# Loading the first four x subtiles over two DMA queues instead of one

### Which function is being tuned?

```python
def _rmsnorm(x, g):
    xf = x.astype(jnp.float32)
    r = lax.rsqrt(jnp.mean(xf * xf, axis=-1, keepdims=True) + EPS)
    return (xf * r).astype(x.dtype) * g

# _mixer: h is the normalised input
proj = jnp.einsum('bsd,de->bse', h, w_in)              # 1024 -> 3072
b_g, c_g, u, z_a, v, z_b = jnp.split(proj, ...)
cu = c_g * u                                           # group A: gated 3-tap convolution
y_a = b_g * conv3(cu) * jax.nn.silu(z_a)
pooled = (window_mean(v) - v) @ pool_w                 # group B: trailing windows 2, 4, 8, 16
y_b = pooled * pool_scale * jax.nn.silu(z_b)
y = jnp.einsum('bse,ed->bsd', jnp.concatenate([y_a, y_b], axis=-1), w_out)

out = _rmsnorm(x + mixer(_rmsnorm(x, norm_g)), final_g)
```

### Which lines change?

The loads of x1 and x3 are taken off SP's queue and issued by ScalarE, ahead of its first activation, which loads the table and waits for a small constant. SP keeps x0, x2, the sample tokens and everything behind them.

```diff
@@ scalar engine, before its first activation
+            for gs in (1, 3):
+                t.dma_start(out=xt[gs][:, :], in_=xp[gs * 128:(gs + 1) * 128, :]).then_inc(m_x[gs], 16)
             act.wait_ge(p_id.sem, p_id.n("neghalf"))
             t.activation(out=junk[:, 0:1], in_=neghalf[:, 0:1], func=AF.Silu).then_inc(a_sq.up("warm"), 1)
             square("x", 0)
@@ SP
             t.dma_start(out=gains_row, in_=gains_d).then_inc(m_g, 16)
-            for gs in (0, 1, 2, 3, 16):
+            for gs in (0, 2, 16):
                 load_x(gs)
             t.dma_start(out=consts[:], in_=const_d).then_inc(m_const, 16)
```

### Where does the old version spend its time?

The page is one execution under the profiler, slowest core; times in us unless marked ns, Lnnn a source line. Parts: engine busy times, 40 slices in busy tenths (PEclk is TensorE's granted clock), DMA queues, the critical chain, the costliest instruction groups (busy, mean ns, idle before and its releaser), DMA issues.

```text
span 277.2 us, 4533 instructions; the slowest of 8 cores (274.2 to 277.2 us)
## 1 busy us (share of the span) xinstructions
PE 259.7 (94%) x1411; PEld 121.4 (44%) x1411; DVE 166.9 (60%) x270; ACT 104.8 (38%) x189; POOL 97.9 (35%) x139
## 2 busy tenths in 40 slices
PE   6989999999699999999899999999999999998980
PEld 2244555555255444444444444444444444443430
DVE  2653487667669634778837635788566317655473
ACT  2625333244344664143423762333334332222131
POOL 1658886011314298700002598400012981000121
PEclk9999999999799999999999999999999999999998
DMA  6999999999207490000004930000003400000033
GB/s 140 268 176 169 162 166 176 207 208 207 90 0 248 150 310 20 0 2 1 2 0 168 299 141 0 1 4 0 0 0 154 156 0 2 0 1 1 2 151 153
DMA packets 9833, 27.28 MB, mean 98 GB/s; under 512 B 2897, under 2 KB 4049, under 8 KB 9041
## 3 DMA queue, kind: packets, MB, share of 16 engines
q1 hardware_dynamic: 7554, 18.47, 20.4%
q0 software_dynamic: 2256, 8.52, 18.7%
HBM read 26.26 MB, written 9.24 MB: 128 GB/s over the span
## 4 chain that ended last, share of the span: by engine, by line
PE 43%; POOL 16%; DVE 13%; DMA 13%; issue 9%; ACT 3%; POOLq 1%; DVEq 1%; ACTq 0%
PE pP L376 15%; DMA w_out_bf<-w_out 13%; PE pO L423 11%; PE pP L423 10%; POOL s2buf L848 6%; POOL s4buf L848 4%; PE pP L321 2%; POOL s8buf L848 2%; DVE sa L706 2%; DVE A L699 2%; ACT A L567 2%; PE pP L328 2%; DVE cu_ext L688 2%; DVE xsb L633 2%; DVE mix L678 2%
## 5 line engine op out<-in xcount | busy, mean ns | idle before, releaser
L376 PE MATMUL pP<-hT,w_in_bf 128*128 128x512 bf16 x768 | 172.8, 379 | 1.2 <-DVE hT L649 0.7
L376 PEld LDWEIGHTS pP<-hT,w_in_bf 128*128 128x128 bf16 x768 | 73.5, 98 | 86.0 <-issue 1.9
L815 POOL TENSOR_SCALAR rh<-ssh 128x1 f32<-128x1 f32 (+1 forms) x17 | 4.8, 284 | 123.7 <-ACT junk L496 123.7
L496 ACT ACTIVATE junk<-hsb 128x1024 bf16<-128x1024 f32 (+1 forms) x17 | 18.0, 1057 | 46.0 <-DVE hsb L722 46.0
L423 PE MATMUL pO<-w_out_bf,mix 128*128 128x512 bf16 x128 | 30.4, 391 | 2.7 <-DMA w_out_bf<-w_out 2.7
L567 ACT ACTIVATE A<-cu_ext,consts_sb 128x512 f32<-128x512 f32 x16 | 11.5, 722 | 54.5 <-DVE cu_ext L688 52.1
L423 PE MATMUL pP<-w_out_bf,mix 128*128 128x512 bf16 x128 | 28.9, 379 | 2.4 <-DVE sa L706 2.4
L732 DVE SCALAR_TENSOR_TENSOR hsb<-hsb,rh,fgb 128x1024 f32<-128x1024 f32 (+1 forms) x17 | 22.4, 1316 | 5.4 <-POOL rh L818 4.0
L848 POOL TENSOR_TENSOR s2buf<-v_ext 128x526 f32<-128x526 f32 (+3 forms) x16 | 23.0, 1435 | 1.7
L496 ACT ACTIVATE junk<-xt 128x1024 bf16<-128x1024 f32 x16 | 16.9, 1055 | 13.5 <-DMA xt<-xp 13.3
L699 DVE SCALAR_TENSOR_TENSOR A<-cu_ext,consts_sb,A 128x512 f32<-128x512 f32 x16 | 12.4, 773 | 15.2 <-ACT A L567 15.2
(11 more groups left out here) (88 smaller groups left out, 245.8 us busy)
## 6 DMA issues: line engine op xcount, KB each, us to landing
xt<-xp SPq DMA_DIRECT2D x16, 512.0 KB, 5.8
yp<-hsb SPq DMA_DIRECT2D x16, 512.0 KB, 2.9
w_in_bf<-w_in POOLq DMA_DIRECT2D x4, 1024.0 KB, 23.2
w_out_bf<-w_out POOLq DMA_DIRECT2D x2, 1024.0 KB, 31.2
w_in_bf<-w_in POOLq DMA_DIRECT2D x4, 256.0 KB, 7.2
w_in_bf<-w_in POOLq DMA_DIRECT2D x2, 512.0 KB, 10.4
v_ext_s<-sp SPq DMA_DIRECT2D x1, 480.0 KB, 11.7
nps<-v_ext_s SPq DMA_DIRECT2D x1, 480.0 KB, 5.9
```

Source lines behind the costliest of these rows:

```text
L376: ins = t.matmul(bank[:, 0:n], lhsT=w_in[:, off + kc * width:off + kc * width + 128], rhs=hT_of(b)[:, kc, 0:n], start=(kc == 0), stop=(kc ...
L496: t.activation(out=junk[0:m, :], in_=src[0:m, :], func=AF.Square, accum_out=dst[0:m, gs:gs + 1]).then_inc(a_sq.up((kind, gs)), 1)
L815: t.tensor_scalar(out=dst[0:m, gs:gs + 1], in0=src[0:m, gs:gs + 1], scalar1=1.0 / D, scalar2=EPS, op0=ALU.mult, op1=ALU.add).then_inc(p_ow ...
```

### How fast was the old version?

| | |
|---|---|
| time, median of 3 runs | 279.77 us (278.48 to 279.98) |
| profiled execution | 278.9 us |
| its span on the slowest core (core 4) | 277.2 us |
| spans of the eight cores | 274.2 to 277.2 us |
| TensorE busy | 259.7 us, 94% of the span |
| VectorE, ScalarE, GpSimd busy | 60%, 38%, 35% |
| granted TensorE clock, core 4 | 0.989 |
| x loads, median from issue to landing | 5.8 us over the kernel, 11.2 us in the first 60 us |

### Did it help?

The kernel now needs 0.63% more time.

| | before | after |
|---|---|---|
| time, median of 12 runs each | 279.13 us | 281.06 us |
| ratio, 95% interval | | 1.0063 (1.0041 to 1.0084) |
| spans of the eight cores | 274.2 to 277.2 us | 275.4 to 278.8 us |
| square of x0 starts, mean of the cores | 5.71 us | 8.81 us |
| w_in's pieces 4 to 6 are issued, mean | 16.10 us | 17.29 us |

The kernel became 0.63% slower, some 1.8 us. One of the twelve runs after, at 317.64 us, fell in a slower state of the chip, and the ratio leaves it out. The means are taken over the eight cores of the two profiles, from the timeline of each core.

What follows compares the result with a forecast made beforehand. TensorE was taken as bound at the start by x0 alone; x0's 1.5 us delay vanishes in the w_out wait (0 us), other cores lose 0.3 us: 279.8 + 0.3 = 280.1 us, range 278.3 to 282.0.

Steps and rivals of the forecast that it cites:

- the likeliest case: Whole kernel: time stays within 0.5% of the kernel before, chance 0.50.
- the slower one: Whole kernel: the change makes it slower, chance 0.30.
- The forecast rise: Cores with a shorter wait for w_out may lose some tenths, put at 0.3 us; 0 us on the profiled core.
- strongest way to the other side: x0 lands 2.8 us later, and TensorE's longer gap or later weight loads push w_out's landing back 2 us: 282 us.
- x0 comes later: Loads at the start: x0, sharing DMA engines with x1, lands between 6.6 and 9.4 us, about 1.5 us later.
- TensorE starts later, and its wait for w_out takes this up: TensorE's opening sequence starts about 1.5 us later; its 2.7 us wait for w_out's second half shrinks to about 1.2 us.
- w_out lands when it did, since the bytes ahead of it stay the same: Landing of w_out's second half depends on the unchanged bytes ahead of it, so the end stays: 0 us on this core.
- 90% busy from the second slice on: DMA engines in the stretch where TensorE stands 2.7 us for w_out's second half, which took 35.0 us to land.

### Why was the prediction right in its number and wrong in its reason?

The forecast was 280.1 us in a range of 278.3 to 282.0 us, with no change beyond 0.5% as the likeliest case; 281.06 us against 279.13 us lies in the range and is slower by 0.63%. So the likeliest case failed, and the slower one, at 0.30, came. The forecast rise was 0.3 us, on a base of 279.8 us that was itself 0.6 us too high; the measured rise was 1.8 us.

The main cause is that GpSimd issued pieces 4 to 6 of the weight matrix w_in 1.19 us later, since it makes the rstd (the normalising factor) of each of the first four subtiles x0 to x3 in the same order of work, and x0 came late. The second weight matrix, w_out, is last in that queue and landed 1.2 us later, and TensorE waits for it. The prediction had this only as its strongest way to the other side, x0 as late as x1 and later weight loads that push w_out's landing back by 2 us, giving 282 us, and not in its sum.

**x0 comes later: right, too small.** The prediction put x0 about 1.5 us later, because x1 on another queue shares the DMA engines. The square of x0, ScalarE's first work on it, started 3.1 us later on the mean of the cores (8.81 against 5.71 us), later than x1's own square before the change (8.33 us). ScalarE issued x1 at 1.06 us, ahead of SP's x0 at 1.47 us, and from 3 to 5 us on core 2 its queue held 73.1% of the engines' time and SP's 22.4%. With both queues kept but each subtile cut into halves, one on each queue in order, x0's square started at 6.39 us and the kernel took 1.0016 (0.9990 to 1.0043) of the time before. So it was mainly the order that made x0 late, and not the second queue by itself. The Trainium skill, "DMA: Bandwidth & Descriptors", section "Queues, rings and completion order", says that each DMA engine takes turns between the queues that have work for it; this trace agrees that both run at once, with shares from nearly equal (48.8% and 57.6% of the time on core 1) to the unequal ones of core 2. The Trainium skill says on the same page, in the section "Issuing engines are not separate DMA queues", that a second issuing engine saves only issue time. That agrees too: from 3 to 12 us core 0 moved 270 GB/s before and 260 GB/s after.

**TensorE starts later, and its wait for w_out takes this up: right.** The first projection started 1.9 us later (22.54 against 20.60 us), and TensorE still waited for w_out on all eight cores, 0.58 to 2.05 us. With eight filler matmuls put before the last gain spreading, and nothing else changed, the projections started 1.4 us later and the kernel took 0.9984 (0.9960 to 1.0009) of the time.

**w_out lands when it did, since the bytes ahead of it stay the same: this step failed.** On the mean of the cores w_out's second half landed 1.2 us later (74.8 against 73.6 us), and TensorE resumed behind it 1.23 us later (74.98 against 73.75 us). The same bytes land at the same time only if the queue always has something issued. GpSimd issues pieces 4 to 6 of w_in behind the rstd of x3, in one order with everything else it does for x0 to x3. That issue moved from 16.10 to 17.29 us, by 1.19 us, and from there to TensorE's resumption it is 57.7 us before and after on the mean (56.1 to 58.5 us on single cores). On core 2, which became the slowest, the issue moved from 14.89 to 18.07 us and the resumption from 72.36 to 76.52 us; from 16 to 20 us its weight queue moved 0.45 MB instead of 0.78 MB. At the 164 GB/s of that core from 20 to 30 us the missing 0.33 MB is an estimated 2.0 us, about half of the 4.2 us on this core.

That the landing hangs on this issue is shown from both sides. With the change kept and x0 as late, but the pieces issued one rstd earlier, w_out landed at 73.3 us and the kernel took 1.0009 (0.9983 to 1.0035) of the time before. With the old loads and only pieces 4 to 6 held back, by some 2.3 us on a core, w_out landed at 74.3 us and the kernel took 1.0051 (1.0025 to 1.0076); part of that may be stretches at half clock, which the change did not bring at this place. With eight filler matmuls on TensorE, w_out was issued 1.3 us later than before and still landed 0.7 us earlier, so neither TensorE's late start nor w_out's own issue is what holds it.

**The row that misled.** The prediction read "90% busy from the second slice on" as a queue that is never short. A digit of that row is the busy share of one fortieth of the span, not its bytes: in the slice from 14 to 21 us both pages show a 9, while core 2 moved 193 GB/s before and 118 GB/s after.

**The slowest core.** The wait of 2.7 us in the prediction's rows was that of one core. Before the change three of the eight cores already issued pieces 4 to 6 at 17.3 to 17.6 us, since their x2 came late; they resumed behind w_out at 74.5 to 75.0 us and would have been the slowest but for one stretch at half clock on the profiled one. What the change did was to put most cores about where those three had been, and cores 0 and 2 beyond them (76.0 and 76.5 us).

**What is open.** Issuing the pieces earlier brought back the time of the slowest core, but not that of all cores: over the runs the mean span of the eight cores was 275.2 us before, 277.2 us after the change and 276.3 us with the pieces issued ahead. So a little under half of what a typical core lost came back. The slowest core came back further, most likely because it now mostly keeps its clock: in 20 of 26 runs of the kernel before, its mean granted clock was 0.987 or lower, with the pieces ahead in 2 of 10. The kernel with two queues and halved subtiles also had a mean span of 276.3 us, so a cost of the second queue by itself is not excluded. Some of the rest goes with TensorE's late start. From TensorE's resumption to the end of the span it was 201.8 us on the seven cores of the profile before that kept their clock behind the wait, and 202.3 us after. 202.2 us showed with TensorE late and the old loads (six cores), and 201.8 us on the three cores with late pieces that kept their clock. What makes these 0.4 to 0.5 us was not found; in the run with TensorE late this stretch was longest, 202.6 us, on the two cores with the shortest recorded waits for w_out (0.25 and 0.36 us).

### What carries over to other kernels?

Before a load is moved to a second queue, look at who waits for the first item of the old queue: here the two queues shared the engines, and what had been first in line was served 3.1 us later. A busy DMA row doesn't mean that a queue is always fed; read its bytes in each stretch, and which issue each stretch hangs on, before counting on "the same bytes, the same landing". Where the issue of a long stream of weights stands behind arithmetic in one engine's order, moving it ahead makes the stream depend less on when the activations arrive. And where the metric is the slowest core, look at the mean of the cores too: a wait that costs one core its clock can hide what the others gain or lose.

### What was not expected of the hardware?

TensorE's granted clock fell to 0.50 (1.2 GHz) after some of these waits. On core 4 of the kernel before, the one whose rows the prediction used, TensorE was idle for the 2.74 us up to 73.85 us, and the windows show the stretch behind it (us; busy time and count of TensorE, its weight loads, VectorE, ScalarE and GpSimd; granted clock, DMA share, GB/s):

```profile
71.20:73.80 2.60, 0.00 (x0) 0.00 (x0) 2.39 (x6) 1.15 (x2) 0.67 (x2) 0.88 0.27 98
73.80:76.60 2.80, 2.75 (x7) 1.02 (x8) 0.74 (x1) 1.15 (x2) 1.84 (x3) 0.50 0.00 0
76.60:79.00 2.40, 2.40 (x22) 1.34 (x21) 1.81 (x6) 0.37 (x1) 0.04 (x1) 1.00 0.00 0
```

The nine matmuls there took 3.45 us, where the same nine took 2.10 us on the other cores, so a wait of 2.7 us cost 4.1 us. In the profile after the change, with waits of 0.58 to 2.05 us, no core showed this at w_out; with pieces 4 to 6 held back, five cores had such a stretch. The length of the wait alone does not tell: core 0 of the kernel before kept its clock behind 2.40 us, and with the pieces held back core 5 kept it behind 2.25 us while core 6 lost it behind 2.17 us.
